# A two-layer block on eight cores: the order at the begin, q and k turned beside the last projections, one block from the output projections to layer 2, and another order in the FFN

**Trace summary.** One profiled execution on the slowest core, in us unless ns is written; L12 is line 12 of the kernel. 1 busy time (PEld: TensorE's weight loads), 2 busy tenths in 40 slices (PEclk: granted clock), 3 DMA queues, 4 the chain that ended last, 5 costly groups with the idle time before them and its releaser, 6 DMA issues. The chain is left out here.

```text
span 807.3 us, 13365 instructions; the slowest of 8 cores (795.7 to 807.3 us)
## 1 busy us (share of the span) xinstructions
PE 735.2 (91%) x5800; PEld 640.0 (79%) x5800; DVE 463.0 (57%) x678; ACT 338.8 (42%) x396; POOL 84.2 (10%) x121
## 2 busy tenths in 40 slices
PE   9999999999899999997899999999899999339875
PEld 9999999999798889997899999887888766213221
DVE  3575687584456547645477777545656112766444
ACT  4355656425589975353334343432537111010000
POOL 0500006001000000000000000003210001414310
PEclk9999999999899999999899999999998988555555
DMA  8554555514133344448666655556759996399995
GB/s 233 187 191 175 178 189 175 191 57 152 54 105 105 105 158 157 157 157 233 233 215 253 216 210 204 208 187 205 284 165 321 316 345 243 119 318 342 338 343 212
DMA packets 24778, 166.21 MB, mean 206 GB/s; under 512 B 3341, under 2 KB 3893, under 8 KB 5264
## 3 DMA queue, kind: packets, MB, share of 16 engines
q1 hardware_dynamic: 19248, 129.09, 46.1%
q0 software_dynamic: 5456, 36.25, 13.3%
q10 hardware_dynamic: 16, 0.01, 0.0%
HBM read 165.20 MB, written 0.14 MB: 205 GB/s over the span
## 5 line engine op out<-in xcount | busy, mean ns | idle before, releaser
L145 DVE TENSOR_TENSOR wL<-ring,wH 128x2048 fp32r<-128x2048 f32 x87 | 199.4, 2292 | 147.7 <-ACT wH L137 147.6
L149 PE MATMUL psum<-inH,wH 128*128 128x256 f32 x728 | 210.4, 289 | 11.9 <-DVE wL L145 10.7
L150 PE MATMUL psum<-inL,wH 128*128 128x256 f32 x728 | 207.7, 285 | 0.0
L151 PE MATMUL psum<-inH,wL 128*128 128x256 f32 x728 | 207.6, 285 | 0.0
L137 ACT ACTIVATE wH<-ring 128x2048 fp32r<-128x2048 f32 x87 | 165.9, 1907 | 97.8 <-PE psum L151 80.9
L149 PEld LDWEIGHTS psum<-inH,wH 128*128 128x128 f32 x728 | 141.4, 194 | 15.0 <-DVE wL L145 12.2
L150 PEld LDWEIGHTS psum<-inL,wH 128*128 128x128 f32 x728 | 141.3, 194 | 0.0
L151 PEld LDWEIGHTS psum<-inH,wL 128*128 128x128 f32 x728 | 141.3, 194 | 0.0
L149 PE MATMUL psum<-wH,inH 128*128 128x256 f32 x368 | 106.1, 288 | 0.8 <-PEq L1001 0.4
L151 PE MATMUL psum<-wH,inL 128*128 128x256 f32 x368 | 104.8, 285 | 0.0
L150 PE MATMUL psum<-wL,inH 128*128 128x256 f32 x368 | 104.8, 285 | 0.0
(11 more groups left out here) (483 smaller groups left out, 1077.9 us busy)
## 6 DMA issues: line engine op xcount, KB each, us to landing
ring<-in_w_stream SPq DMA_DIRECT2D x88, 1024.0 KB, 5.8
own_ring<-in_w_own SPq DMA_DIRECT2D x15, 1024.0 KB, 15.1
ring<-in_w_own SPq DMA_DIRECT2D x4, 1024.0 KB, 20.6
own_late_h<-in_w_own SPq DMA_DIRECT2D x4, 1024.0 KB, 18.1
own_late_l<-in_w_own SPq DMA_DIRECT2D x3, 1024.0 KB, 13.4
w<-in_cmp_w POOLq DMA_DIRECT2D x2, 1024.0 KB, 10.2
x<-in_w_own SPq DMA_DIRECT2D x2, 1024.0 KB, 9.2
xT<-in_xT SPq DMA_DIRECT2D x2, 512.0 KB, 5.3
```

What stands on the lines that cost most here:

```text
L145: dve.tensor_tensor(wL[:, slot, :], ring[:, slot, :], wH[:, slot, :].bitcast(F32), ALU.subtract).then_inc(split_ready, 1)
L149: pe.matmul(out_, lhs[0], rhs[0], start=start, stop=False)
L150: pe.matmul(out_, lhs[0], rhs[1], start=False, stop=False)
L151: return pe.matmul(out_, lhs[1], rhs[0], start=False, stop=stop)
```

**Starting point.**

| | us |
|---|---|
| median of 3 runs | 812.92 (812.64 to 813.65) |
| the profiled execution | 809.03 |
| its span on the slowest core (core 3) | 807.3 |
| spans of cores 0 to 7 | 795.7, 800.7, 799.2, 807.3, 803.4, 805.3, 798.8, 802.2 |
| PE busy on core 3 | 735.2 |
| DVE, ACT, POOL busy | 463.0, 338.8, 84.2 |

**Reference program.**

```python
# first layer (the part the change touches most)
h = rms_norm(x, norm1_gain)
hq, hf, hi, hg, sq, sk, sv, ga, gb = split_cols(h @ w_in, IN_SPLITS)
o_hg = rms_norm(hgrn2_mixer(hq, hf, hi, lower_bounds), hg_out_norm) * sigmoid(hg)
q, k = rms_norm(heads(sq), sb_q_norm), rms_norm(heads(sk), sb_k_norm)
o_sb = stick_breaking(q, k, heads(sv))        # z = q k^T, two log-sigmoids, a cumsum over keys, exp
mixed = sigmoid(ga) * (o_hg @ w_hg_out) + sigmoid(gb) * (o_sb @ w_sb_out)
x = x + mixed @ w_o
gate, up = split_cols(rms_norm(x, norm2_gain) @ w_ffn_in, (FF_HIDDEN, FF_HIDDEN))
x = x + (silu(gate) * up) @ w_ffn_out
# second layer: projections, a gated linear attention (with silu(g) on its output), a sparse
# attention with compressed keys, cross attention to a memory of 256 rows, and a feed-forward
# part that picks experts by sub-keys and gathers their rows
```

**Patch.**

1. *Begin.* The gains are loaded first, and xT's halves, and slab 0 in two halves, each have a semaphore, so that ACT and DVE start on what has landed. 26 warm-up matmuls for 52. Slab 1 is also done hi passes first. ACT splits slab 2 ahead of the squares and DVE ahead of the diagonals; the spread of the norm's roots moves from slab 2 to slab 3, the scaling of xT from slab 3 to slab 4.
2. *q and k.* The block is gone. The transposes of q stand ahead of slab 22 and those of k ahead of slab 23, into banks 4 to 7 both, and DVE writes `qT` and `kT` into the place of the projections. The warm-up ahead of the block is gone. In attention DVE does the hi split of slab 30 (a copy) and both splits of `ohT`, and `sp_m` has a tile of its own.
3. *One block.* Output projections, `w_o`, FFN and layer 2 share one block; the barrier and 14 warm-up matmuls are gone. The first slab of `w_o` is done in two parts: k 0 to 5 for both token tiles, then k 6 and 7, each waiting for the split of its `mix` column.
4. *FFN.* The constants go out beside slabs 53 to 58 instead of ahead of slab 51. ACT splits slab s+1 ahead of the silu of the tile before, so silu is one tile later; DVE splits slab 50 ahead of the norm's row.
5. *Layer 2.* The small slab runs its passes with the hi half of x first, the other behind. ACT does a sigmoid (`gla_sig`) right behind the gates' sigmoid for the silu, and DVE multiplies later.

```diff
-                for i in range(2):
-                    sp.dma_start(xT[:, 4 * i:4 * i + 4, :], ins["xT"][:, 4 * i:4 * i + 4, :]).then_inc(dma_in, 16)
-                sp.dma_start(gains[:, :, :], ins["gains"]).then_inc(dma_in, 16)
-                feed(sp, -1)
+                sp.dma_start(gains[:, :, :], ins["gains"]).then_inc(first_landed[0], 16)
+                for i in range(2):
+                    sp.dma_start(xT[:, 4 * i:4 * i + 4, :], ins["xT"][:, 4 * i:4 * i + 4, :]).then_inc(first_landed[i], 16)
+                for landed, half in zip((first_landed[2], slab_landed[0]), FIRST_HALF):
+                    sp.dma_start(ring[:, 0, half], w_stream[0, :, half]).then_inc(landed, 16)
+                state["fed"] = 1
+                feed(sp, 0)
...
-                keep_warm(pe, 52, 7)
-                first_slab()
-                for s in range(1, N_WIN_TURNED):
+                keep_warm(pe, 26, 7)
+                first_slab(0, 0)
+                first_slab(1, KD)
+                for s in range(2, N_WIN_TURNED):
                     pe.wait_ge(split_ready, s + 1)
-                    if s == 2:
+                    if s == 3:
...
-                project(pe, N_WIN_TURNED, N_WIN_NATURAL, natural_slab, src_in, before=N_WIN_TURNED)
+                project(pe, N_WIN_TURNED, N_WIN_NATURAL - 2, natural_slab, src_in, before=N_WIN_TURNED)
+                for i in range(2):
+                    pe.wait_ge(qk_ms_ready, 3 + i)
+                    pe.wait_ge(qk_turned, 2 * i)
...
+                    mm.then_inc(qk_turned, 1)
+                    project(pe, n_win - 2 + i, 1, natural_slab, src_in, before=n_win - 2 + i)
...
+                slot = (S_IDLE + 1) % RING
+                dve.wait_ge(slab_landed[slot], 16 * ((S_IDLE + 1) // RING + 1))
+                dve.wait_ge(slab_used, S_IDLE)
+                dve.tensor_copy(wH[:, slot, :], ring[:, slot, :]).then_inc(hi_ready, 1)
+                split_lo(dve, S_IDLE + 1)
                 soft(0)
-                split_lo(dve, S_IDLE + 1)
...
+                pe.wait_ge(split_ready, s_wo + 1)
+                pe.wait_ge(bank_read, out_banks + 4 - N_EARLY_OUT + 1)
+                for ks in (range(KD - 2), range(KD - 2, KD)):
+                    for n in range(NT):
+                        mm = part_of_chunk(n, ks)
+                mm.then_inc(slab_used, 1)
...
-                act.wait_ge(G_["copied"], 4)
-                silu = own2T[:, 2:6, :]
-                act.activation(silu, silu, ACT.Silu).then_inc(G_["copied"], 1)
```

More of the change, by code:

```diff
@@ L1000, in build @@
         os_split = sem("sb_output_split")
[L1001 to L1037, removed]
-                                      ALU.mult).then_inc(bank_read, 1)
-                for i in range(4):
-                    split_lo(dve, s_sb + i + 1)
-                    dve.wait_ge(slab_used, s_sb + i + 1)
-                    dve.wait_ge(sig_ready, 4)
-                    dve_chain.step(dve, dve.tensor_tensor(part(i), psum[:, (s_sb + i) % BANKS, :],
-                                                          part(i), ALU.mult))
-                    dve.tensor_tensor(flat(mix, i), flat(mix, i), part(i), ALU.add).then_inc(mix_ready, 1)
-                    dve.sem_inc(bank_read, 1)
-                    dve.wait_ge(mix_hi, i + 1)
-                    dve.tensor_tensor(flat(src_b[1], i), flat(mix, i), flat(src_b[0], i).bitcast(F32), ALU.subtract)
@@ L1049, in build @@
+        mix_lo = sem("mix_lo")
+        out_banks = state["banks"]
+        out_gates = gates
         end_slabs(8 - N_EARLY_OUT)
@@ L1083, in build @@
         own_slots = [own_ring[:, i, :] for i in range(OWN_EARLY)]
-        own_landed = [sem(f"own_landed{i}") for i in range(OWN_RING)]
         own_used = sem("own_slab_used")
@@ L1207, in build @@
         tile_done = sem("ffn_tile_done")
-        wo_banks = state["banks"]
+        first_chunk = [psum[:, b, 0:256] for b in (s_wo % BANKS, 7)]
         end_slabs(4)
@@ L1576, in _ @@
                 for k in range(KD):
+                    pe.wait_ge(norm_hi, KD * last_norm.n + k + 1)
+                    for half in range(2):
+                        pe.matmul(psum[:, s_w2 % W2_BANKS, 0:T], w[half][:, k, 0:P], inH[:, k, :],
+                                  start=(k == 0 and half == 0), stop=False)
+                for k in range(KD):
                     last_norm.wait_lo(pe, k | 1)
-                    mm = three(pe, psum[:, s_w2 % W2_BANKS, 0:T], [v[:, k, 0:P] for v in w], [v[:, k, :] for v in src_in],
-                               k == 0, k == KD - 1)
+                    mm = pe.matmul(psum[:, s_w2 % W2_BANKS, 0:T], w[0][:, k, 0:P], inL[:, k, :],
+                                   start=False, stop=(k == KD - 1))
                 mm.then_inc(slab_used, 1)
```

209 lines of the change are left out of this document (160 added, 49 removed).

**Predicted.** PE, busy 91% of an 807.3 us span, was taken as the bound. Begin 2.4, q and k 5.5, w_o with FFN 9.4 (core 5) and layer 2 1.5 gave 18.8; with 19.9 taken off 812.92, 793 us, range 785 to 801.

**Outcome.** The edit saved 1.5% of the run time.

The changed kernel takes **801.82 us** (median of 6 runs, 799.68 to 817.98), the kernel before 813.02 on the same chip; the ratio is 0.9848 (95% interval 0.9825 to 0.9872), a gain of about 12.4 us by the ratio. I had said 793 us, a gain of 20. The direction holds; the median lies 0.8 us above my range of 785 to 801, and by the ratio, 0.9848 x 812.92 = 800.6, just inside it. The gain was over-estimated by 60%.

A forecast was written before the change was run, and what follows sets the result against it.

The forecast's parts named there:

- Begin: Kernel start, up to slab 2: fewer warm-up matmuls and earlier splits start slab 2 sooner on PE; 2.4 us, bounds 1 and 3.5.
- q and k: Block turning q and k before attention: warm-up, barrier and PE idle time go, transposes move beside slabs; 5.5 us, bounds 4 to 7.
- w_o: Output projection after attention: 28 warm-up rows and a barrier go, the split of mix is covered by matmuls; 3.0 us.
- FFN: FFN's first slabs: two PE stalls and the half clock behind them go; with small waits 6.4 us, 12 on core 3.
- the first stall: FFN, slab 50: its hi split is queued behind silu of tile 0 with its table load; PE waits 4.0 us.
- the second: FFN: constants issued ahead of a slab make it land 14.1 us later; ACT waits 6.29 us, PE 3.8.
- Rival A: Spread constants stall FFN slabs again, or half clocks return behind new idle places; costs 3.8 to 8 us, 797 to 801; chance 0.20.
- Layer 2: Layer 2: one table load saved, small slab's reordering gives nothing or -1.5 us through half clock; 1.5 us, bounds -1.5 and 3.
- Sum: Whole kernel: core 3 gains 24.4 us, core 5 18.8 and becomes slowest at 786.5; span falls 20.8 us, 19.9 taken.
- C: FFN change fails: slab 51 is late for landing, not issue; only begin, q/k and w_o count, 802 us; chance 0.05.
- Rival D: Denser PE work draws down the granted clock, 0.23 us lost per us at 0.81; 110 us of it gives 818; chance 0.03.

**Why the prediction was off, step by step.**

By the traces of the two unaltered kernels, medians of eight cores, and for the ends the slowest:

- **Begin, -2.4 forecast, +0.5 measured (1.5 in the run with the begin alone, some 5 on the core that is latest at slab 24).** This is the step that failed in its mechanism. PE's start (12.6) was right. Slab 2's start was met in number (26.88 on core 4 of the first chip, range 26.1 to 27.2), but there by luck: its lo half was ready at 25.5, and PE was still at slab 1, which half clock had made late. The gain rested on slab 2 being issued "some 1.5 us earlier", and on the median core it goes out at 15.4 us before and after. My figures for the kernel before were those of core 3 of one execution: slab 2 issued at 16.7 and its lo half ready at 28.4, where the median core of the same trace has 15.6 and 27.0. And what I wrote of the queue was wrong: "x lies ahead of it in the queues". It lies behind, and behind a wait of SP for slab 0's split; I had not counted what stands behind the waiting instruction in SP's program. So the squares move from 20.7 to 26.1 us and with them slab 3. With x first, slab 24 is split at 155.5 and 155.2 us, with the old begin in the same kernel at 155.7: by these traces at most 0.5 us of the 2.4 was to be had. The half clock behind the 3.3 us of idle PE was in my bounds; removing it alone gives nothing that can be measured.
- **q and k, -5.5 forecast, -4.7 by the traces, -4.1 by the run that undoes it.** The mechanism holds. PE idles 1.8 us at the barrier where I had put 1.4.
- **w_o, -3.0 forecast, -3.2 measured.** Right, in all traces with part 3.
- **FFN, -6.4 forecast, -5.8 measured by the traces and by the run with it alone.** Right as to the first stall, 4.0 us of PE on every core; the second was smaller than core 3 had shown. Rival A is true at a quarter of its price: up to the FFN's second matrix the stretch behind slab 54 is 0.9 us longer. The 12 us on core 3 were particular to one execution: on the cores of the later trace of the kernel before, PE waits for that slab 1.4 us at most.
- **Layer 2, -1.5 forecast, +0.2 measured.** The table load is saved, about 1.2 us, which is the load's 1.28 us and no more. The hi-first order of the small slab gives nothing, as I said, and the longer wait brings the half clock that I had as the lower bound.
- **Sum.** My terms for core 5 gave 18.8; the misses are 2.9, 0.8, -0.2, 0.6 and 1.7, together 5.8, and 13.0 is what the median core gains up to the cells. The rest is the choice of the base. I took the gain from the slowest core of one execution, 807.3, whose excess (a late slab on core 3, stretches at 0.81 late on cores 2 to 5) is not in the kernel: on another chip its slowest core ends at 798.9. The changed kernel's slowest span, which I put at 786.5, is 787.9 on its second chip. That the absolute span was nearly met is luck: a base 6.4 us too high and a gain 7.8 us too large cancel. On the first chip the slowest span is 800.1. The 801.8 us measured there lies beside what I had priced for A (797 to 801) and for C (802), and neither mechanism took place at that size.
- **Rival D, the clock.** It came on the first chip, and I had its price wrong: 0.23 us for each us. The rows above show 107 matmul rows in 14 us at 0.81; the kernel before shows 119 in the same 14 us at 1.00, here core 0 on the first chip:

```profile
402.00:416.00 14.00, 14.00 (x119) 14.00 (x118) 10.01 (x14) 4.45 (x4) 0.00 (x0) 1.00 0.75 226
```

That is 0.10 us for each us (the 150 us of the execution with the old q and k, 1059 rows for 1183, give the same), and 127 us of it some 13 us, which fits the 12 us by which the changed kernel is slower there than on the second chip. The changed kernel itself has none of it on the second chip, so the change alone does not bring it. Nor does it gain less for it: the kernel before took 812 to 813 us on the first chip and 802 to 805 on four others, and the ratio is the same, so it must have lost about as much there. That is argued from the times and not shown: its one trace of that chip, an execution of 809.03 us, has 0.81 only from 636 us on, 35 to 51 us long on four cores. What sets it off, and whether the change has a part in when it comes, stays open.

The Trainium skill (TensorE: Matmul & The Clock Gate, Part 1: The HAM clock gate) says that the whole die goes to 13/16 of its clock when a third core runs dense matmuls, and that this lasts as long as the load. On the first chip the changed kernel's trace agrees in part: cores 0 to 3 all fall between 24.7 and 26.3 us. But it is pairs that keep step, not dies: cores 0 and 1 share the length of every stretch, and so do 2 and 3, while near 400 us cores 2 and 3 are at 0.81 for 22.1 us and cores 0 and 1 for 16.1; in the execution with the old q and k cores 4 and 5 fall without 6 and 7. As to the rest the traces disagree: in the windows above the clock returns to 1.00 while PE stays gapless, and on the second chip all eight cores run the same work at 1.00.

**What to carry to other kernels.**

Where an issue is moved ahead in a DMA queue's program, look at the wait that it brings along: everything behind it in that program waits too, and a small late transfer (here lbl) can hold an engine that has a weight split queued behind it. Take the base of a sum from several cores or executions, and a gain from what the slowest core loses in every one of them, not in one. And a stall filled ahead of a transfer that is late anyway only becomes a longer wait, and half clock behind it: ask for each wait who ends last, and give warm-up matmuls to the one that remains.

**What the runs showed of the hardware that I had not expected.**

- At a granted clock of 0.81, PE's dense stream of 128x256 matmuls takes 11% more time (107 rows for 119 in 14 us), and not 1/0.81, 23%.
- On one chip the clock went between 1.00 and 0.81 during gapless PE work, in stretches of up to 22 us; on another the same kernel kept 1.00.
- The 0.81 comes to pairs of cores: in the four traces that have it, cores 0 and 1, 2 and 3, 4 and 5, or 6 and 7 enter it within 0.3 us of each other.
- Half clock for 3.4 to 6.8 us followed an idle PE of 1.6 to 4.0 us at the begin on all eight cores of the changed kernel's two traces. Behind the small slab it followed 2.5 us of idle PE on four to eight cores of a trace, and 2.1 us on three and on six in the two traces of the kernel before. 1.95 us of warm-up matmuls in that gap kept it away on all eight.
- Two chips of the same kind differ by 1.3% on one kernel (813 and 802 us) and 1.5% on the other (802 and 790), while the ratio of the two kernels was the same to 0.0005, with intervals of 0.0025 to either side.
